# One decoder layer on one core: the front half in two passes of 512 tokens, four gathered token tiles instead of three

## The chip, the cores and the metric

The kernel runs on one core of one Trainium2 chip. Its metric is the device time of one execution in microseconds (us), from the first to the last instruction and what lies around them. The engines are named as the profile names them: PE (TensorE matmuls; PEld its weight loads), DVE (VectorE), ACT (ScalarE), POOL (GpSimd), SP (SyncE, which here only issues transfers).

## The reference: what is computed

One layer over 1024 tokens of width 1024, in float32. Two groups of eight heads attend (group a with dilated windows, group b as a latent-compressed causal attention), an output product adds them to the residual, and a mixer follows that picks, for each token and each of eight ranking heads, 16 of 16384 single-neuron experts.

```python
h  = x + W_out [ DilatedWindowAttn(heads 0..7) || MLA(heads 8..15) ](RMSNorm(x) @ W_in)
h  = h + PEER(RMSNorm(h))

def peer(hn, w_pq, sub_keys, u_emb, v_emb):          # SEQ 1024, D_MODEL 1024
    q = (t @ w_pq).reshape(-1, PEER_HEADS, 2, PEER_QDIM // 2)
    sc = jnp.einsum('thpc,hpnc->thpn', q, sub_keys)          # 128 keys on each side
    vals, idx = lax.top_k(sc, PEER_TOPK)
    cand = vals[:, :, 0, :, None] + vals[:, :, 1, None, :]
    best, flat = lax.top_k(cand.reshape(...), PEER_TOPK)
    expert = i1 * PEER_NKEYS + i2
    gate = jax.nn.softmax(best, axis=-1)
    ... sum_h sum_k gate * v_emb[expert] * gelu(u_emb[expert] . t)
```

## The kernel before

Tokens lie in eight tiles of 128. The stages follow each other, each in a block of its own that all engines enter and leave together: `project_in` (norm, input products, rotary phases; results go to DRAM), `attend` for group "a", `attend` for group "m", `project_out`, `route` (the ranking), `spread_gates`, `run_experts`. Each engine runs its own list of instructions in the order in which the code writes them, so the order around the change is written out by hand; semaphore waits tie the lists together.

`attend` runs four rounds of two heads. A round has 16 units, one for each head k and query tile i (`N = NT * 2`). Unit i scores its 128 queries against the keys of tiles 0 to i (PE, L622), DVE adds the mask and takes the extreme (L716), ACT exponentiates (L681), PE turns the probabilities (L632), ACT and DVE take turns at copying the turned blocks out of PSUM (L666, L668), PE multiplies with the values (L641), DVE scales the result into `mix` (L728). At a head's start PE turns its queries and keys (L611), at a round's start it waits for SP's loads of the next heads. So unit 7 scores eight tiles of keys and unit 0 one.

`project_out` turns `mix`, multiplies with `w_out` (L801, 256 matmuls of 512 columns), adds the residual, normalises and splits the result into two float32r halves, `hn_hi` and `hn_lo`. `route` ranks head by head for all eight tiles: PE makes the queries and scores, DVE finds the 16 best by `max`, `match_replace` and `max_index` on each tile, POOL and DVE look up the expert numbers. Beside it PE computes 16 "early" activations (`PRE`), two for each head, which later stages need not do.

The mixer is done in two ways. The last five tiles (`TD` = 640 tokens, the dense ones) go through all 16384 experts: `spread_gates` builds for each token its 128x128 table of gates and writes it to DRAM (8 tokens, `OCT`, at a time); `run_experts` walks the experts in 128 chunks of 128, two to a group (`CH`), 64 groups. For each chunk PE makes the activations (L1704: 48 matmuls of 320 columns, 8 slices of the width by three products of the split halves, in two PSUM banks), ACT applies gelu, DVE multiplies with the gates and splits, and PE multiplies with v (L1720: 60 matmuls of 512 columns for each group), whose results DVE adds into `res` (L1883). The first three tiles (`SPT` = 3, the gathered ones) fetch their own rows instead: POOL issues one indirect transfer of 128 rows of 4 KB for each of the 384 slots into a ring of four buffers (`U_RING`, L1681), DVE takes a dot product for each (L1894, `dot`), ACT and DVE turn 128 of them into coefficients, PE turns these (`turn_coef`), and then 384 transfers of v rows (L1688, ring of eight) are summed on PE, four tokens at a time ("a quad", L1747, 16 matmuls). Dot products run at eight for each group in groups 0 to 47, the sums of a tile 16 groups after its dot products; the last sums stand behind the last group (`catch_up`).

## Time and profile before

| | us |
|---|---|
| median of 3 runs | 3618.78 (3610.1 to 3626.18) |
| the profiled execution's own time | 3583.56 |
| its span, first to last instruction | 3581.8 |
| mean granted PE clock | 0.954 |
| PE busy | 3234.6 (90%) |
| DVE busy | 2257.9 (63%) |
| ACT, POOL busy | 1030.3, 976.2 |
| DMA | 715.63 MB, mean 200 GB/s |

All durations below come from that one profiled execution. It is 35 us below the median of the runs, so a sum made against it is carried over to the median by the ratio of the two. The page's chain of work that ended last is PE for half the span; the waits that matter in a stage are read from that stage, since the share of busy time is an average over stages with different limits. In the views of busy time a line reads: from:to in us, its length, then for PE, PEld, DVE, ACT and POOL the busy us and (instructions), then the granted PE clock, the DMA engines' mean busy share, and GB/s. In the views of groups a line reads: line, engine, operation, out<-in with shapes, count, busy us and mean ns of one, then the idle time of the engine before them and what ended it. The granted clock is 1.00 at PE's upper level of 2.4 GHz and 0.50 at its lower one of 1.2 GHz.

### The profile page before, as it was taken

How to read it: one execution, taken by the hardware profiler on the slowest of the kernel's cores; microseconds unless marked ns; L12 is line 12 of the kernel's file. 1: busy time of each engine (PE TensorE's matmuls, PEld its weight loads, DVE VectorE, ACT ScalarE, POOL GpSimd, SP SyncE). 2: the span in 40 equal slices, each digit the busy share in tenths (PEclk: the TensorE clock that was granted, in tenths of full speed). 3: DMA queues.
4: the chain of work that ended last, by engine and by line, in shares of the span. 5: the costliest groups of instructions: out<-in, count | busy, mean ns of one | idle time of the engine just before them, and what ended most of it. 6: DMA issues, size and time to landing. Idle time of an engine off the chain costs nothing.

```text
span 3581.8 us, 48342 instructions
## 1 busy us (share of the span) xinstructions
PE 3234.6 (90%) x17405; PEld 2533.0 (71%) x17405; DVE 2257.9 (63%) x5536; ACT 1030.3 (29%) x1403; POOL 976.2 (27%) x941
## 2 busy tenths in 40 slices
PE   8996998889799983666999999999999999999997
PEld 4444666664587773665988878878878888788885
DVE  2112334543289988995888877777777777644544
ACT  2212333431233324883222222222112222222222
POOL 0000000000012221001333335656556656332222
PEclk9996878999899997998999999999999999999999
DMA  4113111110211110669777879999999999766665
GB/s 184 50 50 114 23 25 34 37 29 36 101 65 61 47 44 1 188 180 316 259 258 258 272 250 365 376 371 354 366 358 382 362 369 378 272 242 246 249 226 192
DMA packets 331453, 715.63 MB, mean 200 GB/s; under 512 B 72960, under 2 KB 166400, under 8 KB 329856
## 3 DMA queue, kind: packets, MB, share of 16 engines
q0 software_dynamic: 110592, 402.70, 30.7%
q1 hardware_dynamic: 213648, 299.95, 24.2%
q10 hardware_dynamic: 7024, 10.51, 0.8%
q8 instruction: 112, 1.84, 0.2%
q14 instruction: 77, 0.63, 0.1%
HBM read 637.58 MB, written 75.50 MB: 199 GB/s over the span
## 4 chain that ended last, share of the span: by engine, by line
PE 49%; DVE 2%; DMA 1%; issue 1%; ACT 0%; POOL 0%; another core or an unknown queue 0%; POOLq 0%; ACTq 0%; DVEq 0%
PE psum L1720 23%; PE psum L1704 21%; PE psum L1747 5%; DMA w<-scr_g 1%; DVE res L1894 1%; DVE res L1883 1%; DVE u_lo L1851 0%; DMA rows<-scr_rows 0%; DVE w_lo L1868 0%; DMA v_ring<-v_rows,eidT 0%; POOL v_ring L1688 0%; DVE v_lo L1873 0%; ACT u_hi L1782 0%; DVE w L1863 0%
## 5 line engine op out<-in xcount | busy, mean ns | idle before, releaser
L1688 POOL DMA_INDIRECT v_ring<-v_rows,eidT x384 | 441.8, 1151 | 617.4 <-PE psum L1747 508.6
L1704 PE MATMUL psum<-hn_hi_e,u_hi 128*128 128x320 f32 x1792 | 556.6, 311 | 27.4 <-DVE w L1863 19.4
L1704 PE MATMUL psum<-hn_lo_e,u_hi 128*128 128x320 f32 x1792 | 555.8, 310 | 0.6 <-issue 0.6
L1704 PE MATMUL psum<-hn_hi_e,u_lo 128*128 128x320 f32 x1792 | 555.2, 310 | 0.7 <-issue 0.7
L1720 PE MATMUL psum<-v_hi,w_hi 128*128 128x512 f32 x1280 | 511.6, 400 | 21.3 <-DVE res L1883 10.6
L1883 DVE TENSOR_TENSOR res<-psum,res 128x512 f32<-128x512 f32 x640 | 431.8, 687 | 125.0 <-PE psum L1720 112.7
L1720 PE MATMUL psum<-v_hi,w_lo 128*128 128x512 f32 x1280 | 501.0, 391 | 0.0
L1720 PE MATMUL psum<-v_lo,w_hi 128*128 128x512 f32 x1280 | 500.9, 391 | 0.0
L1681 POOL DMA_INDIRECT res<-u_rows,eid x288 | 337.5, 1172 | 339.9 <-DVE dots L1894 279.9
L1894 DVE CUSTOM_DVE_ANT_0 res<-res,rows 128x1024 f32<-128x1024 f32 x288 | 349.8, 1220 | 53.8 <-DMA res<-u_rows,eid 31.1
L1704 PEld LDWEIGHTS psum<-hn_hi_e,u_hi 128*128 128x128 f32 x1792 | 338.3, 189 | 32.3 <-issue 28.0
L1720 PEld LDWEIGHTS psum<-v_hi,w_hi 128*128 128x128 f32 x1280 | 241.3, 189 | 147.8 <-issue 78.3
L1788 ACT ACTIVATE psum<-psum 128x640 f32<-128x640 f32 x112 | 77.1, 688 | 933.4 <-PE psum L1704 926.7
L1704 PEld LDWEIGHTS psum<-hn_lo_e,u_hi 128*128 128x128 f32 x1792 | 338.4, 189 | 4.7 <-issue 0.2
L1704 PEld LDWEIGHTS psum<-hn_hi_e,u_lo 128*128 128x128 f32 x1792 | 338.3, 189 | 1.5 <-issue 1.5
L1863 DVE TENSOR_TENSOR w<-psum,w 128x640 f32<-128x640 f32 x112 | 92.3, 825 | 366.0 <-ACT psum L1788 336.8
L1183 POOL TENSOR_TENSOR near<-top_key 128x8 f32<-128x8 f32 (+2 forms) x64 | 12.8, 236 | 1085.6 <-DVEq L1323 1085.6
L1720 PEld LDWEIGHTS psum<-v_hi,w_lo 128*128 128x128 f32 x1280 | 241.3, 189 | 51.6
L1720 PEld LDWEIGHTS psum<-v_lo,w_hi 128*128 128x128 f32 x1280 | 241.6, 189 | 46.4
L1454 PE MATMUL psum<-second,first 128*128 128x128 f32 x1280 | 163.8, 282 | 80.4 <-DVE second L1441 80.0
L1799 ACT ACTIVATE v_hi<-v_raw 128x1024 fp32r<-128x1024 f32 x128 | 128.5, 1051 | 334.6 <-PE psum L1720 289.6
L1454 PEld LDWEIGHTS psum<-second,first 128*128 128x128 f32 x1280 | 151.0, 194 | 93.2 <-DVE first L1438 93.2
(246 smaller groups left out, 5020.0 us busy)
## 6 DMA issues: line engine op xcount, KB each, us to landing
v_raw<-v_rows SPq DMA_DIRECT2D x128, 512.0 KB
u_raw<-uT SPq DMA_DIRECT2D x112, 512.0 KB
w<-scr_g SPq DMA_DIRECT2D x128, 320.0 KB
scr_g<-gates SPq DMA_DIRECT2D x4, 8192.0 KB, 30.5
scr_m<-st_m SPq DMA_DIRECT2D x8, 1024.0 KB
w_raw<-in_w_pq SPq DMA_DIRECT2D x8, 1024.0 KB, 7.1
u_raw_r<-uT SPq DMA_DIRECT2D x16, 512.0 KB, 3.5
scr_g<-gates SPq DMA_DIRECT2D x1, 7680.0 KB, 30.9
```

Source lines behind the costliest of these rows:

```text
L1183: own.mark(eng.tensor_tensor(near[:, :, NEAR_AT[a]:NEAR_AT[a] + NEAR[a]], top_key[:, 0, :, a:a + 1].to_broadcast([P, NT, NEAR[a]]), top_ke ...
L1454: last = nc.tensor.matmul(slot, first[:, b, t, :], second[:, b, t, :], start=True, stop=True)
L1681: pool.indirect_dma_start(u_slot(n % U_RING), None, core.i["u_rows"], bass.IndirectOffsetOnAxis(eid[:, n // P, n % P:n % P + 1], 0)).then_ ...
L1688: pool.indirect_dma_start(v_ring[:, m % V_RING, :], None, core.i["v_rows"], bass.IndirectOffsetOnAxis(eidT[:, m // P, t:t + 1], 0)).then_i ...
L1704: last = nc.tensor.matmul(ps[:, a, 0:COLS], x[:, c, j, :], y[:, j, a * COLS:(a + 1) * COLS], start=m == 0, stop=m == len(terms) - 1)
L1720: last = nc.tensor.matmul(ps[:, OUT_AT + F % OUT_BANKS, :], x[:, b, c, i * P:(i + 1) * P], y[:, c, half * BANK:(half + 1) * BANK], start=m ...
L1747: last = nc.tensor.matmul(ps[k * QUAD:(k + 1) * QUAD, SUM_AT + half, :], strip[:, p % 2, at:at + QUAD], v_ring[:, n % V_RING, half * BANK: ...
L1788: nc.scalar.activation(ps[:, 0:ACTS, 0:COLS], ps[:, 0:ACTS, 0:COLS], ACT.Gelu).then_inc(gelu_ready, 1)
L1799: nc.scalar.activation(v_hi[:, c, :], v_raw[:, c, :], ACT.Copy).then_inc(v_hi_ready, 1)
L1863: nc.vector.tensor_tensor(half, ps[:, 0:ACTS, 0:COLS], half, ALU.mult).then_inc(w_ready, 1)
L1883: nc.vector.tensor_tensor(r, ps[:, OUT_AT + F % OUT_BANKS, :], r, ALU.add).then_inc(added, 1)
L1894: nc.vector.tensor_tensor_reduce(out=x, in0=x, in1=rows[:, :], scale=1.0, scalar=0.0, op0=ALU.mult, op1=ALU.add, accum_out=dots[:, tile % ...
```

## The change

The tokens are split in half. `front(0)` runs `attend` a and m for query tiles 0 to 3 (keys of tiles 0 to 3) and `project_out` for these tiles, then `route` ranks them; they are the gathered tiles, now four (`SPT` = 4). Then `front(4)` runs `attend` a and m for query tiles 4 to 7 (keys of tiles 0 to 7) and `project_out`, and `route` ranks these four, the dense tiles (`TD` = 512). The mask and `w_out` are loaded once for each pass, and the second pass loads two tiles of normalised rows too.

In the second pass, `AHEAD` = 192 of the 512 dot products of the gathered tiles run inside `attend`: POOL issues the transfers, DVE does three dot products after the scaling of every unit (96 in a, 96 in m), and all PSUM copies of those two stages go to ACT (`shared=False`). A round has 8 units instead of 16, in both passes; there are four rounds in each of the four stages.

`route` runs twice for four tiles each; only the second has early activations, one for each head (`PRE` = 8). In `run_experts` a chunk's activations are 24 matmuls of 512 columns in one PSUM bank (two banks taken in turn) and a group's products 48 matmuls of 512. The 320 other dot products spread over groups 0 to 53; 96 of the 128 quads stand in groups 1 to 54, 32 in groups 55 to 63, none behind the last group.

The core of the diff:

```diff
-SPT = 3
+SPT = 4
 TD = SEQ - T0
-PRE = 16
-PRE_STEP, PRE_AT = 8, 3
+U_RING, V_RING = 4, 8
+PRE = 8
+PRE_STEP, PRE_AT = 16, 3
+HT = NT // 2
+AHEAD = 192
...
-def attend(core, mix, mask, group, heads, dim, scr, q_at, k_at, v_at, mix_at):
+def attend(core, mix, mask, group, heads, dim, scr, q_at, k_at, v_at, mix_at, i0, i1, ahead=None):
...
+    M = i1 - i0
+    shared = ahead is None or ahead.shared
+    N = M * 2
...
-            i = u % NT
+            i = i0 + u % M
...
+        if ahead is not None:
+            @block.gpsimd
+            def _(pool):
+                for n in range(ahead.start, ahead.stop):
+                    if n >= core.U_RING:
+                        pool.wait_ge(ahead.dot_ready, n - core.U_RING + 1)
+                    pool.indirect_dma_start(res[:, n % core.U_RING, :], None, core.i["u_rows"],
...
-                if n % 2 == 0:
+                if n % 2 == 0 or not shared:
                     nc.scalar.activation(dst, src, ACT.Copy, scale=s).then_inc(done, 1)
...
+            def dot(n):
+                if n == ahead.start:
+                    dve.wait_ge(ahead.rows_in, 16)
+                dve.wait_ge(ahead.u_row_in[n % core.U_RING], 16 * (n // core.U_RING + 1))
+                x = res[:, n % core.U_RING, :]
+                nc.vector.tensor_tensor_reduce(out=x, in0=x, in1=ahead.rows[:, n // P, :], scale=1.0, scalar=0.0,
...
+            def beside(it, x):
+                if ahead is not None:
+                    done, units = it * N + x, heads // 2 * N
+                    share = ahead.stop - ahead.start
+                    for n in range(done * share // units, (done + 1) * share // units):
+                        dot(ahead.start + n)
...
+                        beside(it, x)
...
-def route(core, hn_hi, hn_lo, slotT, eid, eidT, sgate):
+def route(core, hn_hi, hn_lo, sparse, slotT, eid, eidT, sgate):
...
-                for i in range(NT):
+                for i in range(HT):
                     own.mark(nc.vector.max(values[:, i, 0:8], src[:, i, :]))
...
-                        if z == 0:
-                            early(it * 4 + b * 2)
...
-                    early(it * 4 + b * 2 + 1)
+                    if not sparse:
+                        early(it * 2 + b)
...
+    DOTS_END, TURN_LAST = 54, 54
+    REST = NS - AHEAD
+    HEAD_Q = NQ - QUAD
+    dot_at = [AHEAD + min(REST, REST * g // DOTS_END) for g in range(NG + 1)]
+    quad_at = [HEAD_Q * max(g - 1, 0) // TURN_LAST if g <= TURN_LAST + 1 else
+               HEAD_Q + QUAD * (g - TURN_LAST - 1) // (NG - TURN_LAST - 1) for g in range(NG + 1)]
...
-                for a in range(ACTS):
-                    for m, (x, y, j) in enumerate(terms):
-                        last = nc.tensor.matmul(ps[:, a, 0:COLS], x[:, c, j, :], y[:, j, a * COLS:(a + 1) * COLS],
-                                                start=m == 0, stop=m == len(terms) - 1)
+                for m, (x, y, j) in enumerate(terms):
+                    last = nc.tensor.matmul(ps[:, r % 2, :], x[:, c, j, :], y[:, j, :],
+                                            start=m == 0, stop=m == len(terms) - 1)
...
+            first, hn_hi, hn_lo = front(0, None)
+            route(core, hn_hi, hn_lo, True, None, eid, eidT, sgate)
...
+                second, hn_hi, hn_lo = front(HT, parts)
...
+            route(core, hn_hi, hn_lo, False, slotT, eid, eidT, sgate)
```

Three places where the order of instructions moves. First DVE in `attend` of group a, before, at units 3 and 4 of a head: an `ISA` row with `sm_a,least_a` is the mask step (its second row reads the extreme), `pT_a` a copy of turned blocks, `mix` the scaling of a finished unit.

```order
L716 ISA sm_a,least_a<-psum,mask 128x512
L716 ISA least_a 128x1
L726 RECIPROCAL rden_a<-den_a 128x1
L728 ISA
L728 TENSOR_SCALAR mix<-psum,rden_a 128x64
L714 REGISTER_ALU
L716 ISA sm_a,least_a<-psum,mask 128x640
L716 ISA least_a 128x1
L651 REGISTER_ALU
L668 COPY pT_a<-psum 128x512
```

And now DVE in the second pass of group a, at the same kind of place (units 4 and 7); a row `res,dots<-res,rows_ahead` is one dot product.

```order
L785 RECIPROCAL rden_a<-den_a 128x1
L787 TENSOR_SCALAR mix<-psum,rden_a 128x64
L742 ISA res,dots<-res,rows_ahead 128x1024
L742 ISA dots 128x1
L742 ISA res,dots<-res,rows_ahead 128x1024
L742 ISA dots 128x1
L742 ISA res,dots<-res,rows_ahead 128x1024
L742 ISA dots 128x1
L775 ISA sm_a,least_a<-psum,mask 128x1024
L775 ISA least_a 128x1
L785 RECIPROCAL rden_a<-den_a 128x1
```

The copies have left DVE, and three dot products stand between the scaling of one unit and the mask step of the unit three further on.

POOL in `run_experts`, before, where the first v rows join the u rows (a `DMA` row is one indirect transfer of 128 rows; `u_more` is the fourth buffer of the ring).

```order
L1681 DMA res<-u_rows,eid 128x1024
L1688 DMA v_ring<-v_rows,eidT 128x1024
L1681 DMA res<-u_rows,eid 128x1024
L1688 DMA v_ring<-v_rows,eidT 128x1024
L1681 DMA u_more<-u_rows,eid 128x1024
L1688 DMA v_ring<-v_rows,eidT 128x1024
```

POOL in `run_experts` now, from its first transfers on.

```order
L1776 MEMSET strip 128x2112
L1780 DMA res<-u_rows,eid 128x1024 x6
L1787 DMA v_ring<-v_rows,eidT 128x1024
L1780 DMA res<-u_rows,eid 128x1024
L1787 DMA v_ring<-v_rows,eidT 128x1024
L1780 DMA res<-u_rows,eid 128x1024 x2
L1787 DMA v_ring<-v_rows,eidT 128x1024
```

Before, 128 transfers of u rows stood ahead of the first v row; now both kinds alternate from the second group on, 5.9 u rows and 7.1 v rows to a group until group 54.

## Rows read from the trace of the kernel before

**Rows 1.** The page, part 4: the chain that ended last, by engine.

```profile
PE 49%; DVE 2%; DMA 1%; issue 1%; ACT 0%; POOL 0%; another core or an unknown queue 0%; POOLq 0%; ACTq 0%; DVEq 0%
```

**Rows 2.** Busy time by stage (from:to, length, engines, clock, DMA).

```profile
283.60:583.50 299.90, 256.98 (x1184) 179.31 (x1184) 105.16 (x320) 92.51 (x196) 0.00 (x0) 0.73 0.16 42
583.50:797.70 214.20, 186.48 (x1184) 143.96 (x1184) 103.99 (x320) 88.36 (x192) 0.00 (x0) 0.95 0.16 39
797.70:937.70 140.00, 126.94 (x384) 64.03 (x384) 50.18 (x56) 19.81 (x33) 0.00 (x0) 0.94 0.07 27
937.70:1388.60 450.90, 367.46 (x1922) 310.58 (x1922) 350.09 (x1857) 127.22 (x161) 103.91 (x168) 0.93 0.18 63
1388.60:1636.00 247.40, 163.78 (x1280) 151.04 (x1280) 237.44 (x802) 211.91 (x160) 0.00 (x0) 0.98 0.56 166
1636.00:3553.00 1917.00, 1867.17 (x10707) 1555.65 (x10707) 1338.80 (x1929) 417.42 (x495) 866.37 (x765) 0.99 0.84 307
3553.00:3581.80 28.80, 7.45 (x50) 1.59 (x48) 11.08 (x20) 6.53 (x16) 5.74 (x4) 0.74 0.56 204
```

**Rows 3.** Chain of waits, 2060 to 2130 us (start, length, what).

```profile
2061.82 7.04 PE psum L1704 x48
2068.87 6.82 PE psum L1720 x30
...
2103.98 6.34 DMA rows<-scr_rows
```

**Rows 4.** The page, part 5: costly groups of instructions.

```profile
L1704 PE MATMUL psum<-hn_hi_e,u_hi 128*128 128x320 f32 x1792 | 556.6, 311 | 27.4 <-DVE w L1863 19.4
...
L1720 PE MATMUL psum<-v_hi,w_hi 128*128 128x512 f32 x1280 | 511.6, 400 | 21.3 <-DVE res L1883 10.6
...
L1894 DVE CUSTOM_DVE_ANT_0 res<-res,rows 128x1024 f32<-128x1024 f32 x288 | 349.8, 1220 | 53.8 <-DMA res<-u_rows,eid 31.1
```

**Rows 5.** Groups by shape, 2200 to 3000 us: the sums.

```profile
L1747 PE MATMUL psum<-v_ring,strip 128*32 128x512 f32 x848 | 102.0, 598 | 0.0
```

**Rows 6.** Busy time in the expert stage, with and without dots.

```profile
2200.00:2300.00 100.00, 100.00 (x587) 80.33 (x586) 77.59 (x115) 21.38 (x26) 60.87 (x53) 1.00 0.97 376
...
3100.00:3500.00 400.00, 400.00 (x2340) 323.80 (x2333) 196.70 (x249) 89.03 (x107) 114.17 (x107) 1.00 0.65 236
```

**Rows 7.** Busy time in a stretch of spread_gates.

```profile
1450.00:1500.00 50.00, 34.21 (x273) 31.46 (x272) 50.00 (x171) 44.94 (x35) 0.00 (x0) 1.00 0.65 185
```

**Rows 8.** Busy time in route: start, one head, end.

```profile
937.70:985.60 47.90, 36.15 (x168) 29.70 (x169) 3.30 (x10) 12.90 (x15) 0.00 (x0) 0.85 0.53 189
...
1060.57:1108.94 48.37, 45.51 (x242) 38.64 (x241) 43.88 (x236) 16.49 (x20) 13.03 (x21) 1.00 0.18 60
...
1367.00:1388.60 21.60, 4.16 (x18) 3.10 (x18) 10.76 (x22) 2.95 (x6) 7.00 (x3) 0.56 0.00 0
```

**Rows 9.** Groups by shape in project_out.

```profile
L801 PE MATMUL psum<-w_out,mixT 128*128 128x512 f32 x256 | 111.9, 595 | 0.0
```

**Rows 10.** Busy time in pieces of attention, a and m.

```profile
283.60:307.90 24.30, 0.00 (x0) 0.02 (x1) 0.00 (x0) 1.28 (x1) 0.00 (x0) 0.50 0.93 306
307.90:376.50 68.60, 65.44 (x296) 45.44 (x296) 26.00 (x79) 23.14 (x49) 0.00 (x0) 0.73 0.10 19
313.72:327.45 13.73, 13.73 (x34) 7.73 (x34) 4.19 (x14) 3.58 (x10) 0.00 (x0) 0.52 0.00 1
349.72:376.50 26.78, 26.00 (x169) 19.99 (x168) 12.72 (x42) 11.84 (x24) 0.00 (x0) 1.00 0.16 30
695.42:746.16 50.74, 45.20 (x296) 35.08 (x297) 26.04 (x80) 22.11 (x48) 0.00 (x0) 1.00 0.16 41
700.40:707.51 7.11, 6.81 (x35) 4.38 (x36) 4.19 (x14) 3.70 (x10) 0.00 (x0) 1.00 0.00 0
```

**Rows 11.** Groups by shape in attention: DVE.

```profile
L728 DVE TENSOR_SCALAR mix<-psum,rden_a 128x64 f32 x64 | 18.1, 284 | 52.7 <-PE psum L641 50.2 <-DVE rden_a L726 1.8
...
L716 DVE CUSTOM_DVE_ANT_0 sm_a<-psum,mask 128x1024 f32<-128x1024 f32 x8 | 9.8, 1225 | 20.0 <-PE psum L622 20.0
```

More of the change, by code:

```diff
@@ L107, in _ @@
                 sp.sem_clear(s)
+@dataclass
+class Ahead:
+    start: int
+    stop: int
+    eid: object
+    rows: object
+    dots: object
+    rows_in: object
+    u_row_in: list
+    dot_ready: object
+    shared: bool
 class Core:
@@ L1068, in _ @@
-                        if z == 0:
-                            early(it * 4 + b * 2)
+                        pe.wait_ge(q_out, ONE + (it * 4 + b * 2 + z - 1 if b or z else it * 4))
+                        terms = [(w, x, j) for w, x in ((w_hi, hn_hi), (w_hi, hn_lo), (w_lo, hn_hi)) for j in range(KD)]
+                        for n, (w, x, j) in enumerate(terms):
+                            last = nc.tensor.matmul(ps[:, z, :], w[:, j, cs], x[:, j, :],
+                                                    start=n == 0, stop=n == len(terms) - 1)
@@ L1583, in nth @@
             return ORDER.index(i) + 1
-        def closes(g):
-            return [tile for tile in range(SPT) if g == opens(tile) + SPAN]
         @block.sync
@@ L1639, in _ @@
             load_v(0, 1)
-            load_rows(0)
+            for tile in range(AHEAD // P, AHEAD // P + 2):
+                load_rows(tile)
             load_tail(0)
@@ L1646, in _ @@
             for g in range(NG):
-                if g and g % SPAN == 0 and g // SPAN < SPT:
-                    load_rows(g // SPAN)
+                for tile in range(AHEAD // P + 2, SPT):
+                    if g == group_of(dot_at, (tile - 1) * P) + 1:
+                        load_rows(tile)
                 load_v(g + 1, 0)
@@ L1764, in _ @@
                 activations(g + 1, 0)
-                catch_up(g * STEPS - 1)
+                quads = quads_of(g)
+                for q in quads[:len(quads) // 2]:
+                    sums(q)
                 for tile in turns(g):
@@ L1769, in _ @@
                 activations(g + 1, 1)
-                catch_up(g * STEPS + QUADS - 1)
+                for q in quads[len(quads) // 2:]:
+                    sums(q)
                 out(g, range(FILLS // 2, FILLS))
-            catch_up(sum_step(NS - 1))
         @block.scalar
@@ L1908, in write_strip @@
             def write_strip(g):
-                for tile in range(SPT):
-                    b, late = divmod(g - opens(tile), SPAN // PIECES)
-                    if late or not 0 <= b < PIECES:
+                for p in range(SPT * PIECES):
+                    if strip_group[p] != g:
                         continue
-                    p = tile * PIECES + b
+                    tile, b = divmod(p, PIECES)
                     if p == 0:
```

528 lines of the change are left out of this document (291 added, 237 removed).

## The prediction

> **What bounds the kernel now.** I read the page's chain first: PE holds half of the span, nearly all of it in two lines of the expert stage [rows 1]. Then busy time stage by stage [rows 2], because each stage has its own limit. Attention a (299.9 us) is PE's at a mean granted clock of 0.73, attention m (214.2) is the same work at 0.95; project_out (140.0) is PE's; route (450.9) has DVE at 350 and PE at 367 busy, both near the end that counts; spread_gates (247.4) is DVE's, 237.4 busy; the expert stage (1917.0) has PE busy for 1867.2 and DVE for 1338.8; 28.8 us follow it. So what the change removes from PE in the experts comes straight off, and what it doubles in the front is paid in full unless an idle engine takes it.
>
> **Experts.** Here a chunk's activations take 7.04 us for 48 matmuls and half a group's products 6.82 us for 30 [rows 3], 0.2273 us for one of 512 columns. 848 matmuls of the sums take 102.0 us [rows 5], 0.120 each, 1.92 us a quad. (The mean of a matmul in [rows 4] overlaps its neighbours; I use pitches.) Before: 112 x 7.04 + 128 x 6.82 + 96 x 1.92 = 788 + 873 + 184 = 1846; the other 71 us of the stage are its start and short waits such as the 6.34 us for the row tile at a turn of coefficients [rows 3]. After: 24 matmuls of 512 columns are 5.46 us, for the activations of 120 chunks (8 fewer early ones) and for each half of the products: 120 x 5.46 + 128 x 5.46 + 128 x 1.92 = 655 + 699 + 246 = 1600. That is -246. The other 71 us stay: the first tile's coefficients are ready at the start, so its turn is no new wait.
>
> The transfers are the new risk. A group now lasts 4 x 5.46 + 1.78 x 1.92 = 25.3 us and wants 13.0 indirect transfers of 0.524 MB, four chunk halves of 0.524 MB and 0.52 MB of gates: 9.5 MB, 374 GB/s. The stretch with dot products carried 376 GB/s at a share of 0.97 with PE 100% busy [rows 6]. At the good end this costs nothing; if only 350 could be had, 27.1 us a group, some 95 us over 54 groups. I take +10, near the row that carried as much. DVE: 77.6% of a group of about 31.7 us is 24.6 us now [rows 6]; two dot products (1.22 each [rows 4]) and two additions fewer, and tiles of 512 instead of 640, leave about 20 of 25.3, the same share. In groups 55 to 63 3.6 quads a group pass through a ring that holds two, 1.9 MB of rows for each; I take +10 (0 to 30). The tail of 28.8 us [rows 2], where before the last quads ran, loses about 10. Term: -246 + 20 - 10 = **-236** (-256 to -120).
>
> **spread_gates.** DVE's 237.4 us are 80 steps of 8 tokens, 2.97 us each, and DVE is busy for 50.0 of 50 us [rows 2, 7]. 16 steps fewer: **-47**.
>
> **route.** It is run twice, at half width. One head takes about 48 us with 43.9 of DVE [rows 8]; nearly all of DVE's operations are for one tile or proportional to tiles, but the split of the weights (2.4 us for each head, an estimate from its 2048 elements at the dot product's 1.22 us for 1024) and small ones don't shrink: 43.9 / 2 + 2 = 24, with waits 26.5. PE's queries shrink too, and it has one early activation or none, so DVE keeps the pace. The start (47.9) loses 10.9 us of queries (48 x 0.2273) and about 9 for an early activation that no longer stands in it: 28. The end (21.6) becomes 15. 2 x (28 + 8 x 26.5 + 15) = 510, **+59** (+30, with no waits, to +125, with PE at its lower clock in the heads with activations).
>
> **project_out.** The 256 matmuls cost 111.9 of 140.0 us [rows 2, 9]; PE is idle for 13, and the whole of what lies beside the product is 28. The start and end are paid twice: between +13 and +28, **+16**. The blocks and counters that are added: **+5** (0 to 10), too small to have a row.
>
> **Attention.** The masks, the first heads' tiles and the start cost 24.3 us [rows 10], paid twice with 1 MB of rows more: 24 and 27. A round of group a takes 68.6 us and one of m 50.7, although the work is alike; a's units 0 to 3 take 13.73 us with the clock at 0.52, m's 7.11 at 1.00 [rows 10]. In a the clock falls in each round when PE waits for the next heads, and is at the upper level again only when unit 7 begins (the row from 349.72, at 1.00, is unit 7 of the first head and all of the second). Units 4 to 6 of the first head therefore run at the lower level: from 327.45, where the row of units 0 to 3 ends, to 349.72, 7.42 us each. At the upper level units 4 to 7 take about 3.8 (a head of m is half of 50.74 less the 7.11 and about 3 for the start).
>
> Pass 1 has only units 0 to 3. A round is twice these and about 6.5 for the start and end (700.40 - 695.42 is 5.0 for its first part): 20.7 at the upper level, 34 at the lower one. For a I take the lower one in all rounds, because no unit comes in which the row shows the clock returning; for m 23, since it got it back early in a round. In pass 2 a unit has on DVE a mask step (1.225 us at 1024 keys, about 1.0 on the mean), a scaling (0.28), a reciprocal and read (0.2) [rows 11] and three dot products of 1.22 [rows 4]: 5.2 us. At the upper clock DVE sets the pace, 8 x 5.2 + 7 = 48.5 a round; at the lower one PE does, 8 x 7.42 + 7 = 66, and the dot products are free. The masks of a unit stand behind the dot products of the unit three earlier, so PE is one unit ahead and a late mask does not add to the 5.2. POOL's transfers meet an idle queue (share 0.16 [rows 2]). For a I take three units at the lower clock, then the upper: 57; for m 50. ACT takes all copies: 92.5 and 88.4 us busy in stages of 300 and 214 [rows 2], so it has room.
>
> Together 24 + 4 x 34 and 6 + 4 x 23, then 27 + 4 x 57 and 6 + 4 x 50 (6 is what m's 214.2 leaves beside four rounds of about 52): 719, against 299.9 + 214.2 = 514. **+205**. With the upper clock throughout: 617, +103. With the lower one throughout: 863, +349.
>
> **The sum.** -236 - 47 + 59 + 16 + 5 + 205 = +2 on the profiled execution's 3583.6: 3586. The median of the runs stands 0.98% above that execution: 3621.
>
> **A rule of the Trainium skill.** Ahead of it the row: in spread_gates PE works 34.2 of 50 us, in short bursts, and the clock is 1.00 [rows 7]; in a's rounds it falls at a pause of some us. The Trainium skill (TensorE: Matmul & The Clock Gate, the part on a second failure mode, psum-queue depth-cycling) says that small idle gaps between groups of matmuls that cycle through PSUM can be enough to make the clock swing between its levels. In pass 2 PE would have such gaps in every unit. By that rule the second rival comes and the sum is +102; by the row of spread_gates it need not, and it is +2.
>
> **The rivals.** (1) *The clock holds in attention.* The dense rounds of pass 2 run at the upper level from the start and a's pass 1 gets it back: attention +103, the sum -100, 3484, carried over **3518**. For it: m's 0.95 and spread_gates' 1.00. Against: a's 0.73 with PE nearly always busy. (2) *The other side: PE falls to its lower clock in pass 2 and stays.* At the upper clock PE has work for about 3.8 of DVE's 5.2 us; if these pauses make the clock fall, each unit is PE's at 7.42. Pass 2 becomes 4 x 66 in a and m: +36 and +64, sum +102, 3686, **3722**. For it: a's rounds. Against: m's rounds get the clock back within a few units, and at the lower level PE has no pauses. It decides against the change as soon as more than 8 of the 52 units of pass 2 that I put at the upper clock fall back (2.2 us each, 18 us). (3) *The experts become bound by transfers.* 350 GB/s: +85, 3671, **3707**. For it: the share of 0.97 [rows 6]. Against: PE was fully busy there. That the dot products ahead shorten the experts is no part of my sum: the stage is PE's, and they only lower its transfers; if they do nothing, the sum stays.
>
> **How the numbers follow.** The forecast, 3621, has 0.50: about 45 us to either side for the unsure terms of route, experts and attention; a third of it lies under 3601, a third in 3601 to 3637 (0.5% either side, about what a measurement of this kernel can tell from no change), a third above. Rival 1 has 0.25, nearly all faster; rival 2 0.15 and rival 3 0.10, nearly all slower. Faster 0.16 + 0.24 = 0.40, same 0.16 + 0.03 = 0.19, slower 0.41. The range runs from 3505 to 3725, which leaves out about 0.10 under (rival 1's lower part) and 0.10 above; the forecast's own range is 3565 to 3680.
>
> **What would show it.** In the profile after: the stage of experts at about 1690 us with PE over 95% busy (a DMA wait ahead of dot products or sums would be rival 3); spread_gates at 200; two rankings of about 255 with heads of 26 to 27; attention's four stages at 160, 98, 255 and 206 us, with clocks near 0.5, 0.9, 0.75 and 0.95. A stage m of pass 2 near 270 at 0.5 is rival 2, stages a near 107 and 221 at 1.00 rival 1. What would make it wrong besides: heads of route that shrink less than by half, since waits between DVE and POOL don't shrink with tiles.

## The result, and the profile after

The changed kernel takes 3663.4 us in the median of its runs against 3615.5 before: the ratio is 1.0132, with a 95% interval of 1.0086 to 1.0177. The forecast was 3621 (3505 to 3725), no change, with slower (0.41) and faster (0.40) about even. So the time lies in the range, 42 us above the forecast, and the kernel is a little slower. The profiled execution after has a span of 3662.5 us, 80.7 above that of before. About 30 of these belong to the comparison: the profiled execution of before (3583.6) was near the lower end of that kernel's runs (3580 to 3658 over all the comparisons below), the one of after stands at its median.

The page of the changed kernel, part 4, and busy time by stage (from:to, length, then PE, PEld, DVE, ACT, POOL busy, granted clock, DMA share, GB/s): attention a, m, output product and ranking of the first pass, the same four of the second, spread_gates, experts, tail. They answer [rows 1] and [rows 2].

```profile
PE 38%; DMA 4%; POOL 2%; issue 1%; DVE 1%; SPq 1%; ACT 0%; POOLq 0%; ACTq 0%
```

```profile
283.60:427.60 144.00, 105.84 (x368) 70.87 (x368) 41.05 (x152) 35.63 (x92) 0.00 (x0) 0.54 0.21 66
427.60:535.90 108.30, 85.04 (x368) 62.81 (x368) 41.05 (x152) 30.43 (x88) 0.00 (x0) 0.66 0.16 39
535.90:617.60 81.70, 66.55 (x192) 33.94 (x192) 25.27 (x28) 10.61 (x17) 0.00 (x0) 0.88 0.15 58
617.60:854.60 237.00, 125.62 (x532) 101.82 (x532) 190.07 (x1041) 40.29 (x60) 64.99 (x168) 0.74 0.13 40
854.60:1147.80 293.20, 216.86 (x848) 157.61 (x848) 155.35 (x320) 77.31 (x152) 110.36 (x96) 0.60 0.65 211
1147.80:1397.80 250.00, 188.58 (x848) 144.22 (x849) 156.04 (x320) 77.35 (x152) 112.50 (x96) 0.68 0.69 229
1397.80:1478.50 80.70, 65.71 (x192) 33.62 (x192) 25.28 (x28) 10.61 (x17) 0.00 (x0) 0.88 0.02 7
1478.50:1730.00 251.50, 181.47 (x780) 141.63 (x780) 194.60 (x1065) 83.13 (x111) 65.19 (x168) 0.87 0.24 80
1730.00:1930.60 200.60, 131.08 (x1024) 120.88 (x1024) 190.11 (x642) 169.68 (x129) 0.00 (x0) 0.97 0.53 158
1930.60:3662.50 1731.90, 1641.59 (x8004) 1172.36 (x8004) 1182.18 (x1708) 398.90 (x528) 976.49 (x833) 0.98 0.94 359
```

The reader is to see the two long lines of the second pass: 293.2 us with PE at 0.60 and 250.0 at 0.68, DVE busy for only some 155 in each, and POOL, idle there before, and the DMA engines, at a share of 0.16 there before [rows 2], at work. Put beside the stages of before and beside the forecast:

| stage | before | forecast | after |
|---|---|---|---|
| attention, all stages | 514.1 | 719 | 795.5 |
| of these, pass 1 (a + m) | | 160 + 98 | 144.0 + 108.3 |
| of these, pass 2 (a + m) | | 255 + 206 | 293.2 + 250.0 |
| project_out | 140.0 | 156 | 162.4 |
| route | 450.9 | 510 | 488.5 |
| spread_gates | 247.4 | 200 | 200.6 |
| experts and tail | 1945.8 | 1710 | 1731.9 |

The differences of the last column from the first are +281, +22, +38, -47 and -214, together the +81 of the span. The terms outside attention came out within 22 us of their forecast. The one that was far off is the second pass of attention: 543 us instead of 461.

What holds DVE up in the second pass (engine, line, for whom it waited: us, times, longest):

```profile
DVE mix L787 <- PE psum L664: 73.0, 37, 3.8
DVE res L742 <- DMA res<-u_rows,eid: 55.6, 55, 3.8
```

And a turn from one round of a to the next, on PE (start us, us, engine, line): the turn of the next round's first unit waits 7.74 us for ACT, which waited for a mask that stands on DVE behind the dot products of the round before. The granted clock falls in that wait: it was 1.00 from 1005 to 1010 us and 0.50 from 1015 to 1020. Below it the end of the stage on DVE: PE's last matmul is over at 1136.1, DVE still has two units' dot products, with waits for their rows, and the next stage's loads start at 1147.76.

```profile
1009.16 2.63 PE L645 MATMUL psum<-kT_a,qT_a 64*128 64x512 f32 x8 [0.76 <-ACT kT_a L691]
...
1019.53 1.33 PE L655 MATMUL psum<-ident,pr_a 128*128 128x128 f32 x5 [7.74 <-ACT pr_a L714]
```

```profile
1137.27 0.28 DVE L787 TENSOR_SCALAR mix<-psum,rden_a 128x64 f32<-128x64 f32 x1
1137.47 1.22 DVE L742 CUSTOM_DVE_ANT_0 res<-res,rows_ahead 128x1024 f32<-128x1024 f32 x1
...
1139.55 1.23 DVE L742 CUSTOM_DVE_ANT_0 res<-res,rows_ahead 128x1024 f32<-128x1024 f32 x1 [0.86 <-DMA res<-u_rows,eid]
...
1142.30 1.23 DVE L742 CUSTOM_DVE_ANT_0 res<-res,rows_ahead 128x1024 f32<-128x1024 f32 x1 [1.52 <-DMA res<-u_rows,eid]
```

### The profile page after: what moved, and what is told of

It reads as the page before. It is cut to its first block and busy times, and to the rows that moved or that the text cites. A ratio compares the mean times of both kernels' runs of the same rounds, so it can differ in the third digit from the quotient of the medians.

```text
span 3662.5 us, 42824 instructions
## 1 busy us (share of the span) xinstructions
PE 3066.2 (84%) x13852; PEld 2166.6 (59%) x13852; DVE 2262.2 (62%) x5688; ACT 1000.5 (27%) x1495; POOL 1329.7 (36%) x1365
## 5 line engine op out<-in xcount | busy, mean ns | idle before, releaser
L1787 POOL DMA_INDIRECT v_ring<-v_rows,eidT x512 | 624.0, 1219 | 374.6 <-PE psum L1857 248.1
L1780 POOL DMA_INDIRECT res<-u_rows,eid x320 | 350.7, 1096 | 324.3 <-DVE dots L2000 249.5
L1830 PE MATMUL psum<-v_hi,w_lo 128*128 128x512 f32 x1024 | 400.9, 391 | 0.0
L1814 PE MATMUL psum<-hn_hi_e,u_hi 128*128 128x512 f32 x960 | 376.4, 392 | 23.8 <-DVE u_lo L1957 23.8
L1814 PE MATMUL psum<-hn_hi_e,u_lo 128*128 128x512 f32 x960 | 377.5, 393 | 0.0
L1814 PE MATMUL psum<-hn_lo_e,u_hi 128*128 128x512 f32 x960 | 377.4, 393 | 0.0
L677 POOL DMA_INDIRECT res<-u_rows,eid x192 | 222.9, 1161 | 315.5 <-DVE dots L742 263.6
L1857 PE MATMUL psum<-v_ring,strip 128*32 128x512 f32 x2048 | 256.6, 622 | 45.3 <-DMA v_ring<-v_rows,eidT 40.6
L742 DVE CUSTOM_DVE_ANT_0 res<-res,rows_ahead 128x1024 f32<-128x1024 f32 x192 | 229.5, 1223 | 55.9 <-DMA res<-u_rows,eid 55.6
L1814 PEld LDWEIGHTS psum<-hn_hi_e,u_hi 128*128 128x128 f32 x960 | 181.5, 189 | 64.0 <-issue 24.4
L477 PE MATMUL psum<-w_in,hT 128*128 128x512 f32 (+1 forms) x512 | 210.8, 574 | 0.0
```

Source lines behind the costliest of these rows:

```text
L477: last = nc.tensor.matmul(ps[:, 2 + c, 0:width(c)], hT[:, k, j, :], w_in[:, j, c * BANK:c * BANK + width(c)], start=j == 0, stop=j == KD - 1)
L677: pool.indirect_dma_start(res[:, n % core.U_RING, :], None, core.i["u_rows"], bass.IndirectOffsetOnAxis(ahead.eid[:, n // P, n % P:n % P + ...
L742: nc.vector.tensor_tensor_reduce(out=x, in0=x, in1=ahead.rows[:, n // P, :], scale=1.0, scalar=0.0, op0=ALU.mult, op1=ALU.add, accum_out=a ...
L1780: pool.indirect_dma_start(u_slot(n % U_RING), None, core.i["u_rows"], bass.IndirectOffsetOnAxis(eid[:, n // P, n % P:n % P + 1], 0)).then_ ...
L1787: pool.indirect_dma_start(v_ring[:, m % V_RING, :], None, core.i["v_rows"], bass.IndirectOffsetOnAxis(eidT[:, m // P, t:t + 1], 0)).then_i ...
L1814: last = nc.tensor.matmul(ps[:, r % 2, :], x[:, c, j, :], y[:, j, :], start=m == 0, stop=m == len(terms) - 1)
```

## The experiments

Every run was compared with the kernel before on the same chip; the times of the changed kernel itself are the 3663.4 above. The kernel before has a median of 3609 to 3612 beside these runs and of 3615.5 beside the changed kernel. Between executions the same code differs: in pass 1, a took 130 to 140 us and m 96 to 108, and the changed kernel was at the slow end of both (139.6, counted from its first load, and 108.4). In pass 2 unchanged code took 287 to 293 us in a and 250 to 253 in m (experiments 7 and 9 beside the changed kernel). So I read differences of a stage only where they are larger than some 10 us, and of the whole only where they are larger than some 20.

**1. Without the dot products ahead.**

```diff
-        if ahead is not None:
+        if False:
             @block.gpsimd
...
-                    for n in range(done * share // units, (done + 1) * share // units):
-                        dot(ahead.start + n)
+                    if done == 0 and ahead.start == 0:
+                        dve.wait_ge(ahead.rows_in, 16)
```

> The changed kernel without the 192 dot products and their transfers in the second pass of attention (left out altogether, their places are zero); copies stay on ACT, the expert stage is as in the changed kernel. Theory A (the dot products stand ahead of masks on DVE, PE waits, above all at a round's start, and its clock falls there): the second pass loses most of its excess over the forecast, stage a from 293 to about 245 us, m from 250 to about 210, the run about 85 us shorter. Theory B (PE at its lower clock sets the pace of pass 2 and the dot products are hidden beside it): stage a stays above 275, m above 235, the run under 35 us shorter.

Measured: 3521.1 us, 142 less than the changed kernel, 0.979 (0.973 to 0.986) of before. The two stages of the second pass:

```profile
839.90:1078.60 238.70, 202.58 (x848) 144.67 (x848) 44.56 (x128) 75.84 (x152) 0.48 (x1) 0.65 0.17 49
1078.60:1240.50 161.90, 135.22 (x848) 103.48 (x848) 44.48 (x128) 75.32 (x152) 0.00 (x0) 0.96 0.18 42
```

a takes 238.7 us instead of 293, m 162 instead of 250. Theory A's size for m was too small, and theory B's numbers did not come: the 96 dot products of a cost 54 us, those of m 88. Each costs 0.74 us on the mean, of the 1.22 it takes. In m the clock without them is 0.96.

The mean of a hides what its rounds show. Here are three rounds of a without the dot products, then the same three of the changed kernel, each from its first scaling to that of the next round:

```profile
878.00:944.40 66.40, 63.81 (x213) 45.65 (x214) 11.14 (x33) 19.23 (x38) 0.00 (x0) 0.50 0.09 20
944.40:987.50 43.10, 38.77 (x213) 28.01 (x214) 11.23 (x33) 18.30 (x37) 0.00 (x0) 0.89 0.14 31
987.50:1030.80 43.30, 39.01 (x213) 28.10 (x213) 11.09 (x33) 19.10 (x40) 0.00 (x0) 0.86 0.13 30
```

```profile
897.70:959.50 61.80, 49.49 (x213) 36.73 (x214) 38.90 (x81) 19.41 (x38) 26.55 (x24) 0.67 0.70 226
959.50:1027.80 68.30, 57.73 (x213) 41.57 (x214) 38.72 (x81) 19.22 (x38) 27.12 (x24) 0.57 0.63 204
1027.80:1095.40 67.60, 57.66 (x213) 41.50 (x214) 38.64 (x81) 19.22 (x38) 27.98 (x24) 0.58 0.63 206
```

Without any dot product a round takes 66.4 us at a clock of 0.50 and 43 at 0.86 to 0.89. A straight line between these (an estimate) gives 56 to 62 us at the clocks of the changed kernel, whose rounds took 62 to 68, about 6 more each. So in a most of what the dot products cost goes with a clock that comes back in two of these rounds without them and not with them.

**2. The dot products without their transfers.**

```diff
-        if ahead is not None:
+        if False:
             @block.gpsimd
...
-                dve.wait_ge(ahead.u_row_in[n % core.U_RING], 16 * (n // core.U_RING + 1))
...
-                nc.vector.tensor_tensor_reduce(out=x, in0=x, in1=ahead.rows[:, n // P, :], scale=1.0, scalar=0.0,
+                nc.vector.tensor_tensor_reduce(out=x, in0=ahead.rows[:, n // P, :], in1=ahead.rows[:, n // P, :], scale=1.0, scalar=0.0,
```

> The changed kernel with the 192 dot products on DVE in attention, but without their transfers (the dot products multiply the token's row with itself, same size). Theory C (the waits for gathered rows, 55.6 us on DVE in the trace, and the transfers' collision with the loads of queries, keys and values are the cost): 40 to 60 us shorter than the changed kernel. Theory A: under 25 us shorter, since the dot products' own 230 us on DVE remain. Theory B: no difference beyond 10 us.

Measured: 3604.0 us, 59 less.

```profile
845.00:1120.10 275.10, 229.81 (x848) 164.40 (x848) 153.35 (x320) 77.22 (x152) 0.00 (x0) 0.57 0.15 42
1120.10:1343.30 223.20, 176.11 (x848) 134.54 (x848) 152.91 (x320) 76.98 (x152) 0.00 (x0) 0.74 0.13 31
```

18 us less in a and 27 in m; the rest of the 59 is the first pass and the spread of executions, since its code there is unchanged. So of the 142 us about 45 come with the transfers: waits for rows, and loads of the next heads that land later (theory C, at the lower end of its range). About 97 stay with the dot products themselves, with what they do to the clock. Three rounds of a in this run:

```profile
882.90:947.70 64.80, 61.45 (x213) 44.66 (x214) 38.40 (x80) 19.33 (x38) 0.00 (x0) 0.53 0.09 21
947.70:1009.90 62.20, 57.25 (x213) 41.08 (x214) 38.27 (x81) 19.23 (x38) 0.00 (x0) 0.58 0.09 21
1009.90:1066.50 56.60, 50.05 (x213) 35.70 (x214) 38.28 (x81) 19.34 (x38) 0.00 (x0) 0.68 0.11 23
```

The line of experiment 1 gives 64.5, 61.5 and 55 us for rounds without dot products at these clocks, an estimate within 2 us of each. So in a, at a given clock, the dot products themselves cost next to nothing, and the 6 us a round of the changed kernel come with the transfers, ahead of the masks as they stand there.

**3. The dot products behind the masks.**

```diff
-                        beside(it, x)
+                        late.append((it, x))
+                        if x == N - 3:
+                            beside(*late.pop(0))
+                    if kind == "score" and x and late:
+                        beside(*late.pop(0))
```

> The changed kernel with the same dot products one place later on DVE: behind the mask step of the same unit instead of ahead of it, and those of a round's last two units behind the first masks of the next round. Theory A: PE's long waits at round starts go, 30 to 70 us shorter. Theory B: within 10 us. Theory C: under 20 us shorter, since the waits for rows stay.

Measured: 3639.4 us, 24 less; the second pass has 287.6 and 244.7 us, 11 less, the rest is in the first, whose code is the same. PE's work from its first to its last matmul did get shorter, 255 to 244 us in a and 229 to 219 in m; half of that was lost again at the ends of the stages, where the last dot products now stand (PE idle for 24.5 instead of 19.8 us behind a, 18.5 instead of 12.6 behind m). Two rounds of a, 59.9 us at 0.59 and 61.6 at 0.58, now lie on the line of experiment 1 with their transfers. So the place of the dot products ahead of the masks is a small part of their cost; I had thought it the main one.

**4. Keeping PE busy at round starts.** Extra matmuls that compute nothing of use; 128 columns of identity by 512 of the mask, into banks that the next real write overwrites; seven at each round's start (the expectation counts six).

```diff
+            def warm(count, bank):
+                for _ in range(count):
+                    nc.tensor.matmul(ps[:, bank, :], core.ident[:, :], mask[:, 0:BANK], start=True, stop=True)
...
+                        if x < 2 and True:
+                            wait_bank(it, of_unit[x][0])
+                            warm(2, 4 + of_unit[x][0] % 2)
                         pe.wait_ge(prob_ready, ONE + it * N + x + 1)
```

> The changed kernel with extra matmuls of no use on PE (128x128 by 128x512, written to PSUM banks that the next real write overwrites) at each round's start: one ahead of the first head's turn, two behind it, two ahead of the turns of units 0 and 1; in all four stages of attention, six a round, 24 rounds' worth of none other. Theory D (the clock falls because PE is idle at round starts; keeping it busy there holds the upper level): pass 1 falls from 144 + 108 to about 115 + 92 us, granted clocks from 0.54 and 0.66 to above 0.9; pass 2 by 30 to 60 us. If the fillers only cost their time (about 0.6 to 1.2 us each, 96 of them): 60 to 100 us longer. Theory A for pass 2: little gain there, since the waits for DVE are longer than the fillers.

Measured: 3647.0 us, 16 less. Pass 1: a 126 us (139.6 from its first load in the changed kernel) with a clock of 0.82 instead of 0.54, m 105 (108) at 0.89 instead of 0.66. Pass 2: 297 and 249, no shorter. In the first pass the clock does rise when PE is kept busy at round starts, in a to a gain of 13 us on the changed kernel and of 4 to 13 on the spread of all runs without fillers. In the second pass it rose only to 0.64 (from 0.60) in a and to 0.77 (from 0.68) in m, so for a this run decides nothing.

**5. The same in the kernel before.**

> The kernel before with the same six extra matmuls at each round's start in attention (one ahead of the first head's turn, two behind it, two ahead of the turns of units 0 and 1). Theory D (the clock falls because PE pauses at round starts): group a, at the lower level for about 35 of 68.6 us of a round, gets shorter by 10 to 17 us a round, 40 to 68 us in all, less the fillers' own time of about 20 us: 20 to 60 us shorter than before. If the level doesn't follow from the pauses: 20 to 30 us longer.

Measured: 3552.4 us, 0.983 (0.977 to 0.989) of before. Groups a and m of that run, from their first transfer on:

```profile
290.10:542.00 251.90, 221.73 (x1241) 151.57 (x1241) 104.08 (x320) 93.88 (x196) 0.00 (x0) 0.95 0.19 46
542.00:767.10 225.10, 205.42 (x1240) 153.32 (x1240) 104.11 (x320) 88.41 (x192) 0.00 (x0) 0.98 0.15 38
```

a takes 251.9 instead of 295.4 us (counted in the same way), its clock is 0.95 instead of the 0.73 of [rows 2]; m takes 225.1 instead of 214.2. That is the largest gain by one edit among the kernels that do all of the work, and it has nothing to do with the change.

**6. The same in group a alone.** (The condition `group == "a"` ahead of each `warm`.)

> The kernel before with the extra matmuls in group a alone. In the run with them in both groups, a lost 43 us and m gained 11. If that 11 is the fillers' own time (m had its upper clock already): 3541, 11 us less than that run. If it is a spread of the clock between executions: no difference.

Measured: 3569.9 us, 0.989 (0.985 to 0.993). Not 11 us less but 17 more: m took 238.7 us at a clock of 0.84 in the profiled execution, against 214.2 at 0.95 [rows 2] and 225 with fillers. Neither expectation was right. The runs with fillers in both groups lie within 5 us of each other (3549.9 to 3554.5), those with fillers in a alone within 28 (3546.5 to 3574.1): by these four and seven runs, the fillers in m hold a clock that without them is there in some executions and not in others. The mean clock of each run bears this out: 0.969 and 0.970 for the two runs under 3550, 0.961 or 0.962 for the five above 3566. The runs of before go with their clock in the same way (0.954 at 3580, 0.931 at 3658); in which stage they differ is not shown, since only one of them has a trace.

**7. Fillers at every unit of m's second pass.**

> The changed kernel with two extra matmuls ahead of every unit's turn (and three at a round's start) in the second pass of m alone, 76 in all, where PE pauses. Theory G (of what the dot products cost there, 162 to 250 us, a large part is the clock, 0.68, which falls because of PE's pauses): granted clock above 0.9 and the stage 15 to 40 us shorter in spite of the fillers' time. Theory H (DVE alone sets the pace, the clock costs nothing): the clock rises but the stage stays at 250 or gets longer.

Measured: 3650.9 us. The stage:

```profile
1128.30:1383.10 254.80, 210.42 (x1000) 137.81 (x1001) 155.87 (x320) 76.07 (x152) 122.53 (x96) 0.90 0.69 225
```

The clock rises from 0.68 to 0.90 and the stage stays as long (254.8, before 250.0). Alone this does not prove theory H, because the fillers take 76 us of PE themselves. In 24 of the 32 units PE reached the turn only after its probabilities were there, 71 us late in all (38 in the changed kernel), so the fillers may have taken back what the clock gave. Single rounds of m tell more: the changed kernel, experiment 3 (also three dot products a unit, behind the masks), and experiment 8 (two).

```profile
1169.50:1229.70 60.20, 51.76 (x213) 39.42 (x212) 38.93 (x80) 19.19 (x39) 28.26 (x24) 0.63 0.72 238
```

```profile
1149.20:1207.30 58.10, 46.76 (x243) 35.78 (x241) 39.27 (x80) 20.89 (x42) 28.96 (x23) 0.79 0.70 222
```

```profile
1223.90:1271.60 47.70, 40.59 (x213) 31.59 (x212) 29.31 (x65) 19.13 (x39) 20.70 (x16) 0.79 0.65 212
```

With three dot products a round takes 58 to 60 us at 0.63 as at 0.79; with two, at the same 0.79, it takes 48. The 10 us are 1.3 for each of the eight dot products that are gone. So in m, with three dot products a unit, DVE's row of them and its waits set the pace, as theory H has it, and not the clock.

**8. 128 dot products ahead instead of 192.** (`AHEAD = 128`.)

> The changed kernel with 128 of the dot products ahead instead of 192 (two in each unit instead of three); the expert stage takes the 64 others, 7.1 u rows a group instead of 5.9. Theory A (each dot product ahead costs attention about 142 us / 192 = 0.74 us, from the run without them, and the expert stage has room on DVE): attention 47 us shorter. Theory E (the expert stage then wants 10.1 MB in 25.3 us, 398 GB/s, and is bound by transfers): that stage 15 to 90 us longer, so no gain or a loss. With no theory E: the run 40 to 50 us shorter.

Measured: 3639.6 us, 24 less, but pass 1, whose code is the same, is 17 us shorter in the traces. Attention's second pass is shorter by 24 in a and 51 in m; the expert stage is longer by 72 (1804.2). Busy time in 1300 us of it, and what PE waited for:

```profile
1900.00:3200.00 1300.00, 1242.35 (x5968) 895.10 (x5967) 1012.51 (x1503) 294.59 (x383) 836.28 (x700) 0.98 0.99 383
```

```profile
PE psum L1857 <- DMA v_ring<-v_rows,eidT: 89.5, 35, 7.9
```

The DMA engines are at 0.99 and carry 383 GB/s where 398 would be needed; PE waits 89.5 us for v rows (40.6 in the changed kernel). Both theories were right, and their sums cancel: a dot product costs about 1.15 us in either place (75 / 64 and 72 / 64), the third of a unit in attention as much as the seventh of a group in the experts. In a, where the clock decides, this is a mean and not the price of one.

**9. The ring and the sums of the last groups.**

```diff
-U_RING, V_RING = 4, 8
+U_RING, V_RING = 4, 11
...
+                if len(quads) >= 3:
+                    parts = [quads[:H - 1], quads[H - 1:H], quads[H:H + 1], quads[H + 1:]]
```

> The changed kernel with a ring of 11 instead of 8 v rows and, in groups 55 to 63, the three or four sums of a group put at four places between its products instead of two. Theory F (the ring, not the transfers' rate, makes PE wait in these groups: 340 us there hold 255 us of work on PE): 20 to 45 us shorter, all of it in the last 350 us of the run. If the transfers' rate is the limit: within 10 us.

Measured: 3616.5 us, 47 less, of which 40 in the expert stage (1692.1). The last groups of the changed kernel and of this one (both from 3300 us on, where the dot products end):

```profile
2000.00:3300.00 1300.00, 1290.59 (x6296) 937.45 (x6295) 997.44 (x1455) 310.02 (x403) 812.03 (x678) 1.00 0.98 379
3300.00:3640.00 340.00, 299.40 (x1520) 195.12 (x1522) 140.91 (x188) 67.32 (x91) 143.04 (x139) 0.95 0.80 300
```

```profile
3300.00:3600.00 300.00, 288.44 (x1489) 186.86 (x1487) 132.68 (x178) 65.61 (x90) 134.11 (x131) 0.99 0.85 324
```

PE's share goes from 299 of 340 us to 288 of 300. PE's waits for v rows from 3300 us on go from 34.4 to 3.8 us, and the transfers rise from 300 to 324 GB/s. So their rate was not the limit, as theory F says: a ring of two quads, with a group's sums put in two places, was too short for groups that take 3.6 quads. The run changes the ring and the places at once; which of them brought the gain is not shown.

**10. Copies shared again, without dot products ahead.** (`shared` true in the second pass, on the kernel of experiment 1.)

> The changed kernel without the dot products ahead and their transfers, as in the first run without them, and the copies out of PSUM shared between ACT and DVE again in the second pass. Prices the move of the copies to ACT: if it costs nothing, the same time as that run (3521 us) within 0.5%; if ACT's row of copies is on PE's path, 15 to 40 us shorter, in the second pass alone.

Measured: 3520.8 us, the same. In the profiled executions a was 14 us shorter (224.7) and m 1.5; the medians don't confirm more than the spread.

**11. What the runs pointed to, together.** 96 dot products in a, 64 in m, 32 in the second output product; masks first; ring of 11; fillers in a's first pass. In the output product `beside` is eight dot products ahead of each tile's addition.

```diff
+                cuts = (0, 96, 160, 192)
+                parts = [Ahead(cuts[z], cuts[z + 1], eid, rows, dots, rows_in, u_row_in, dot_ready, False)
+                         for z in range(3)]
...
+                beside(n, 0)
                 add(n, 0)
```

> The changed kernel with the parts that the runs pointed to: 96 dot products ahead in a (three a unit), 64 in m (two a unit), 32 in the second output product (eight ahead of each addition of a tile, where DVE has 55 of 81 us free); dot products behind the masks; ring of 11 v rows and the last groups' sums at four places; extra matmuls at round starts in the first pass of a alone. From the changed kernel's 3663: ring and sums -40 to -47, the third dot product of m's units -50 (the run with two in each), masks first -10 to -24, fillers -13, the 32 dot products in the output product 0 to +20: 3540 to 3570, 1.5 to 2% faster than before. If the dot products only move their cost to the output product (0.74 us each or more): 3580 or above.

Measured: 3544.3 us, 0.984 (0.980 to 0.988) of before, 119 less than the changed kernel. Second pass a, m, output product, and the experts:

```profile
833.90:1112.40 278.50, 216.90 (x848) 156.51 (x848) 156.40 (x320) 76.85 (x152) 113.68 (x96) 0.60 0.69 222
1112.40:1299.60 187.20, 145.95 (x848) 110.80 (x848) 118.38 (x256) 75.95 (x152) 79.13 (x64) 0.86 0.69 216
1299.60:1396.10 96.50, 66.83 (x192) 33.85 (x192) 62.98 (x92) 10.61 (x17) 40.83 (x32) 0.82 0.54 180
1848.90:3538.40 1689.50, 1633.24 (x8004) 1167.13 (x8004) 1179.89 (x1708) 399.78 (x528) 973.90 (x833) 0.99 0.96 368
```

m loses 63 us (187.2), the output product gains 16 for its 32 dot products, the experts lose 42. With this the changed order does beat the kernel before, by as much as the fillers alone do.

**12. The same, with copies shared in a.** Fillers in both groups of pass 1, and a's copies in pass 2 shared between ACT and DVE again.

> The run with moved dot products (3544 us) with two more parts: the extra matmuls at round starts in both groups of the first pass, and the copies out of PSUM shared between ACT and DVE again in group a of the second pass alone, where PE at its lower clock leaves DVE room. If the 14 us that sharing brought to that stage without dot products hold beside them, and m's first pass gets to about 92 us: 3520 to 3535. If DVE, with 96 dot products, is late with the copies: that stage 5 to 20 us longer, 3545 to 3560.

Measured: 3580.1 us, 0.995 (0.993 to 0.997). a's second pass became 322.7 us at a clock of 0.53, 44 more than in the run before and more than I had allowed: its rounds took 70 to 73 us at clocks of 0.50 to 0.60, those of the run before 60 to 62 at 0.58 to 0.64. How much of this is DVE being late with its half of the copies (PE's waits put 7 us down to them) and how much the lower clock is not separated. Either way the change's move of the copies to ACT is needed beside dot products.

## Why the prediction came out as it did

- **What bounds what, and the sum by stages: right.** Experts 1600 us of PE's work and 374 GB/s: PE was busy for 1290.6 of 1300 us with 379 GB/s at a share of 0.98 (the line from 2000 above). The third rival did not come, and experiment 8 shows how near it was: 14.2 transfers a group instead of 13.0 and the transfers set the pace.
- **The last groups: mis-sized.** I took +10 (0 to 30) for the ring of two quads; experiment 9, with the sums put at other places too, puts it at 40. With that the expert term would have been -206; it was -214.
- **route: right in mechanism, too dear.** 488.5 instead of 510: a head of the first ranking takes 25 us rather than 26.5, and the second ranking is 14.5 longer than the first. PE is busy for 56 us more there (181.47 against 125.62, for the early activations above all), so most of that is hidden beside DVE.
- **project_out, spread_gates:** +22 against +16 (and +5 for blocks), -47 as forecast.
- **Attention, pass 1: right in sum, by two misses that cancel.** 252 against 258. a stayed at the lower clock nearly throughout (0.54), as argued from the row of its units 0 to 3 [rows 10], but took 144 instead of 160, 30 us a round rather than 34. m took 108 instead of 98, at 0.66 and not the 0.9 I expected.
- **Attention, pass 2: mis-sized, and the only large miss.** The step was "For a I take three units at the lower clock, then the upper: 57; for m 50." PE's work from first to last matmul was 255 us in a and 229 in m, 64 and 57 a round: 27 and 29 us more than forecast over four rounds.
  - In a the clock did not come back after three units of a round: it was 0.57 to 0.67 over the three rounds shown, and the rounds lay near the 66 that I gave for the lower level. That price was right, 66.4 in the one round at 0.50 throughout, and so was "the dot products are free" at that level: experiment 2 finds no cost of theirs at a given clock. They cost by the clock that stayed down, and by the transfers, some 6 us a round.
  - In m "DVE sets the pace" was right and its 48.5 a round too low. From the scaling of one unit to the next DVE took 6.1 us on the mean, not 5.2, and at a round's turn 15.4, against 11.5 without dot products. Without the transfers (experiment 2) two rounds took 51.4 and 51.3 us, so the waits for rows (30 us in the stage, 31 times) are most of what is missing. That a ring of four rows is too short for bursts of three is how I read them; no run has a longer one.
  - The ends of the stages, to which I gave nothing: behind a PE is idle for 19.8 us, behind m for 12.6, against 7.8 and 2.8 without dot products (experiment 1). That is the last units' dot products, alone on DVE, some 12 and 10 us.
- **The second rival (the clock falls in pass 2 and stays): it came in a, and half in m.** Its price for a, 27 + 4 x 66 = 291, is near the 293.2 measured, though 12 of these are the end of the stage. In m it gave 270 and the stage took 250 at 0.68; there its 66 a round looks near the 57 measured, but rounds at 0.63 and at 0.79 were as long (experiment 7), so the clock was not what held the stage. I gave this rival 0.15; against it I had that m's rounds get the clock back within a few units and that PE has no pauses at the lower level. It did pause in a, busy for 49 to 58 us of rounds of 62 to 68. The Trainium skill (TensorE: Matmul & The Clock Gate, the part on psum-queue depth-cycling) describes a clock that swings when PE idles for short times between groups of matmuls that cycle through PSUM; the trace of m agrees, 0.96 without the dot products and 0.68 with them.
- **"If they do nothing, the sum stays": wrong as a reason.** I held the dot products ahead to be of no use to the experts, because that stage is PE's. It is PE's only while 192 of them are gone; with 64 back it is 72 us longer. They are worth their place, but at the same price, so the change gains nothing by where it puts the last third of them (75 us less in attention, 72 more in the experts).
- **The carrying over to the median:** the sum was made against an execution at the fast end and scaled up by 0.98%. For the kernel after, span and median differ by 0.03%, so the scaling added 35 us that the new kernel doesn't have; without it the forecast would have been 3586 and the miss 77 us, the whole of the attention term. Two errors partly cancelled, so that the time lies only 42 us from the forecast is in part luck.

What stays open: why the clock stays down in a beside dot products, since neither masks first (0.58) nor fillers at round starts (0.64) brought it back; what a longer ring of gathered rows would do to the waits in m; and how the 40 us of experiment 9 divide between the ring and the places of the sums. That the clock carries the time in a rests on a straight line through the rounds of one execution without dot products; no run raised that stage's mean clock by more than 0.04.

## What to carry to other kernels

Idle time of an engine inside a lock-step of three engines is not room: DVE was idle for nearly half of attention's second pass, and work put there still cost 0.74 us of each 1.22, so price such work from a run with it taken out, or put it where the engine waits for one long product (0.49 us each in project_out). Where work can go to two places, price the last piece in both; here it cost the same, and the best split put a part into a third place. And when a clock looks like the cause of a long stage, raise it and look whether the time follows (a before, -43 us); and since what raises it costs time of its own, compare single rounds at like clocks too. That told two stages of the same code apart: one went with the clock, the other did not.

## What the runs showed of the hardware

- Some seven matmuls of no use at each round's start raise the granted clock of a whole stage, 0.73 to 0.95 in group a before, and shorten it by 43 us with their own time counted in. In m's second pass, with 76 of them, the clock rose from 0.68 to 0.90 and nothing was gained (250 to 255 us).
- A round of a without dot products took 66.4 us at a granted clock of 0.50 and 43.1 and 43.3 at 0.89 and 0.86, the same code in one execution.
- The same code at the same place ran at different clocks in different executions: m of the first pass at 0.66 to 0.80 (108 to 96 us), m of the kernel before at 0.95 in one and, behind another a, at 0.84 (214 to 239 us). The spread of the kernel before (3580 to 3658 us) narrows to 5 us in the four runs with fillers in both groups.
- The DMA engines carried 379 GB/s on the mean over 1300 us at a share of 0.98, with stretches of 50 us at 408, and 383 at a share of 0.99 where some 398 were wanted (experiment 8). No run got more over such a time from this mix of indirect rows of 4 KB and blocks of 512 KB.
